# Order of wide and narrow attention units in layer 0 of a two-layer token backbone

### What does this kernel compute?

```
# neighbourhood attention: latent queries, then context queries
s = concatenate([s_win + bias, s_ctx]);  p = softmax(s);  o = p_win @ v + p_ctx @ vc
yc_nat = softmax_attention(nqc, nkc, nvc)                  # layer 0 only
# differential attention: latent over [context ; latent], context over context
a1 = softmax(q1 @ k1.T * scale);  a2 = softmax(q2 @ k2.T * scale)
o = (a1 - lam * a2) @ v
yc_diff = head_rms(diff_core(q1c, q2c, k1c, k2c, dvc, lam), diff_g) * (1 - lam_init)   # layer 0 only
```

### What was edited?

In both attention stages the list of units is no longer in order of the tiles. The wide units go in pairs, and after each pair comes one narrow unit: wide, wide, narrow, and so on to a last narrow unit. In layer 1 the narrow list is empty, and the order is what it was. The steps of the GLA output on VectorE (G_STEPS) and the square root on ScalarE are put at units 1 to 7 in both layers (in layer 0 they were at 5 to 11), the wait for the bias is asked for at the first two wide units by count, and the sums of squares of differential attention go to the column of their tile and head.

```
+def mingled(long, short):
+    out = []
+    for i, x in enumerate(long):
+        out.append(x)
+        if i % 2 and i // 2 < len(short):
+            out.append(short[i // 2])
+    return out
...
-    pairs = [(t, c) for t in range(tq, NT) for c in range(2)]
+    pairs = mingled([(t, c) for t in range(CT, NT) for c in range(2)], [(t, c) for t in range(tq, CT) for c in range(2)])
...
-    first_wide = wide.index(True)
...
-    G_STEPS = range(first_wide + 1, first_wide + 8)
+    G_STEPS = range(1, 8)
...
-                        if p < first_wide + 2:
+                        if sum(wide[:p]) < 2:
...
-    units = [(t, h) for t in range(tq, NT) for h in range(HEADS)]
+    units = mingled([(t, h) for t in range(CT, NT) for h in range(HEADS)], [(t, h) for t in range(tq, CT) for h in range(HEADS)])
...
+                    at = (t - tq) * HEADS + h
                     nc.scalar.activation(sq[:, 0:dv], O[:, u % 2, 0:dv], ACT.Square, scale=factor,
-                                         accum_out=rstat[:, 0, u:u + 1]).then_inc(oev, 1)
+                                         accum_out=rstat[:, 0, at:at + 1]).then_inc(oev, 1)
```

### What did one profiled run look like?

One profiled execution on the slowest core, in us unless ns is written; L12 is line 12 of the kernel. 1 busy time (PEld: TensorE's weight loads), 2 busy tenths in 40 slices (PEclk: granted clock), 3 DMA queues, 4 the chain that ended last, 5 costly groups with the idle time before them and its releaser, 6 DMA issues. The chain is left out here.

```text
span 4955.0 us, 35255 instructions
## 1 busy us (share of the span) xinstructions
PE 2341.1 (47%) x11617; PEld 1107.7 (22%) x11617; DVE 2605.1 (53%) x5995; ACT 439.8 (9%) x915; POOL 2528.9 (51%) x2656
## 2 busy tenths in 40 slices
PE   7996997252062052051154397789425025025025
PEld 3434754110010010010012363465301001001001
DVE  2116569644745745835745600556962762862840
ACT  1005521000000000000000000352100000000000
POOL 1101105566666666666666544020666666666665
PEclk9996898676576576575587698789767567567567
DMA  6840027899999999999999988102999999999998
GB/s 224 259 151 20 2 101 265 328 355 374 371 355 384 356 355 385 356 363 376 356 386 397 359 314 346 46 20 92 357 364 363 382 357 368 380 360 369 377 368 318
DMA packets 450770, 1494.08 MB, mean 302 GB/s; under 512 B 59506, under 2 KB 92230, under 8 KB 443934
## 3 DMA queue, kind: packets, MB, share of 16 engines
q0 software_dynamic: 368640, 1342.34, 71.4%
q1 hardware_dynamic: 45800, 74.83, 4.5%
q10 hardware_dynamic: 36150, 74.65, 4.5%
HBM read 1475.51 MB, written 16.14 MB: 301 GB/s over the span
## 5 line engine op out<-in xcount | busy, mean ns | idle before, releaser
L1736 POOL DMA_INDIRECT experts_U<-in_peer_u_dram,experts_expert x768 | 732.6, 954 | 870.5 <-PE experts_acc L1955 470.9
L2282 DVE CUSTOM_DVE_ANT_0 experts_U<-experts_U,experts_acc 128x1024 f32<-128x1024 f32 x768 | 916.9, 1218 | 151.9 <-issue 123.2
L2282 DVE CUSTOM_DVE_ANT_0 experts_V<-experts_V,experts_acc 128x1024 f32<-128x1024 f32 x512 | 612.3, 1219 | 648.8 <-DMA experts_V<-in_peer_u_dram,experts_expert 487.0
L1743 POOL DMA_INDIRECT experts_V<-in_peer_v_dram,experts_turned x640 | 603.7, 943 | 421.8 <-issue 166.7
L1743 POOL DMA_INDIRECT experts_U<-in_peer_v_dram,experts_turned x640 | 607.4, 949 | 277.7 <-issue 177.6
L2098 PE MATMUL experts_pair<-small,experts_w 128*128 128x128 f32 x10 | 4.8, 475 | 1544.8 <-DVE experts_w L2241 961.8
L2112 PE MATMUL experts_acc<-experts_V,experts_lent 128*32 128x512 f32 x2560 | 494.6, 844 | 331.8 <-DMA experts_V<-in_peer_v_dram,experts_turned 261.5
L2112 PE MATMUL experts_acc<-experts_U,experts_lent 128*32 128x512 f32 x2560 | 473.9, 785 | 298.4 <-DMA experts_U<-in_peer_v_dram,experts_turned 246.3
L1736 POOL DMA_INDIRECT experts_V<-in_peer_u_dram,experts_expert x512 | 479.5, 936 | 211.6 <-issue 112.5
L2098 PEld LDWEIGHTS experts_pair<-small,experts_w 128*128 128x128 f32 x10 | 1.8, 182 | 1547.7 <-DVE experts_w L2241 963.4
L427 PE MATMUL proj_acc<-W,HT 128*128 128x512 f32 (+2 forms) x832 | 327.0, 548 | 3.4 <-DMA W<-in_w_in_dram 1.9
(11 more groups left out here) (272 smaller groups left out, 3000.6 us busy)
## 6 DMA issues: line engine op xcount, KB each, us to landing
proj_ada<-in_ada_w_dram ACTq DMA_DIRECT2D x40, 1024.0 KB, 5.5
W<-in_w_in_dram SPq DMA_DIRECT2D x9, 2048.0 KB, 10.7
experts_U<-in_peer_u_dram,experts_expert POOLq DMA_INDIRECT x768
experts_QT<-in_w_in_dram ACTq DMA_DIRECT2D x12, 960.0 KB
experts_V<-in_peer_v_dram,experts_turned POOLq DMA_INDIRECT x640
experts_U<-in_peer_v_dram,experts_turned POOLq DMA_INDIRECT x640
PR<-in_ada_w_dram SPq DMA_DIRECT2D x8, 1024.0 KB, 17.2
experts_U<-in_w_out_dram SPq DMA_DIRECT2D x4, 2048.0 KB, 11.3
```

The source lines that it names most:

```text
L1736: pool.indirect_dma_start(into, None, u_rows, bass.IndirectOffsetOnAxis(ap=s.expert[:, j % 2, k:k + 1], axis=0)).then_inc(done, 16)
L1743: pool.indirect_dma_start(into, None, v_rows, bass.IndirectOffsetOnAxis(ap=s.turned[:, j % 2, e:e + 1], axis=0)).then_inc(done, 16)
L2282: nc.vector.tensor_tensor_reduce(out=rows, in0=rows, in1=h_bank(), scale=1.0, scalar=0.0, op0=ALU.mult, op1=ALU.add, accum_out=s.dots[:, j ...
```

### How fast was the old version?

| | |
|---|---|
| time, median of 3 runs | 4947.4 us (4946.1 to 4952.26) |
| profiled execution, its own time | 4956.75 us |
| its span | 4955.0 us |
| TensorE busy | 2341.1 us (47%) |
| VectorE busy | 2605.1 us (53%) |
| ScalarE busy | 439.8 us (9%) |
| GpSimd busy | 2528.9 us (51%) |
| neighbourhood stage of layer 0 | about 468 to 551 us of the span |
| differential stage of layer 0 | about 552 to 658 us of the span |
| mean granted TensorE clock, 500 to 508 us, then 508 to 516 us | 0.50, then 0.98 |

### What was predicted before the run?

Differential attention was taken as bound by each unit's VectorE-ScalarE chain plus TensorE's queue behind wide units, neighbourhood attention by TensorE among wide units. +12 and +2 to +3 us gave +15 us, so 4962 us, range 4952 to 4972.

### Faster or slower?

Run time stayed within half a per cent, up by 0.37%.

The kernel became slower: 4976.2 us (21 runs, 4961.28 to 4999.69) against 4956.34 us for the kernel before in as many runs beside it. The ratio is 1.0037, with a 95% interval of 1.0026 to 1.0048, so the change costs about 18 us (4956.34 x 0.0037), between 13 and 24; the two medians lie 19.9 us apart.

The account below looks back on a forecast made before the run.

Parts of the forecast that it names:

- two terms of the sum: Layer 0's attention stages: +12 us for narrow units in differential attention, +2 to +3 us in neighbourhood attention.
- TensorE's queue: Layer 0 differential attention: seven narrow units between wide ones each wait about 1.7 us more for TensorE, +12 us.
- The clock in the middle of the stage: Layer 0 differential attention: the forecast had no term for losing the granted TensorE clock mid-stage.
- the way to the other side: Both layer 0 stages: clock full sooner, slow stretches (some 10 us) go, about 4940 us; faster by over 0.2%, chance 0.06.
- Start and end: Layer 0 differential attention: last narrow unit shortens the end some 2 us; wide start at low clock costs about as much.
- Neighbourhood attention: Layer 0 neighbourhood stage: four narrow units between wide ones cost 4.9 us each, shorter tail returns 3; +2 to +3 us.

### Why was the prediction right in its direction and wrong in its time?

The main cause of the slower time is the mixing of narrow units among wide ones in differential attention: its stage in layer 0 went from 105.8 to 122.1 us, of which about 10 us are waits of VectorE for TensorE's scores at full clock and about 7 us the lower TensorE clock. With all narrow units last and no mixing it took 104.9 us and the kernel 0.9987 of before (0.9973 to 1.0). With differential attention alone mixed, the kernel was slower by a factor of 1.0031, with neighbourhood attention alone mixed by 1.0004, which is no difference.

- **Direction and size of the effect.** Slower by 15 us was forecast, and 18 us (13 to 24) was measured. That the two are so close is luck: two terms of the sum were too large, by about 2 us each, and a third of about 7 us was missing.
- **TensorE's queue: held in kind, 12 us forecast and about 10 measured.** The prediction said that after a wide unit TensorE needs 4.2 us before the next wide scores are there, while a narrow unit's chain takes 2.5, and so put 1.7 us on each of seven narrow units. At full clock the next wide maxima began 3.9 us after the narrow ones, and a narrow unit among its like takes 2.42. A wide, wide, narrow triple took 12.6 us against 11.1 for the same units unmixed: 1.5 us for each narrow unit, an estimated 10 us in all (7 x 1.49 = 10.4). The 4.2 was too large because the first map of the wide scores was whole 1.6 us after their start (624.82 to 626.41) and not 1.9: these eight products took 1.56 us here, and 2.24 in the row that the prediction read. VectorE's wait for scores was 0.8 us over the stage before and 18.7 us after, slow stretches of the clock included. The order in the queue is only part of it: with the wide scores moved ahead of the older outputs, and the clock held up, the triple still took 12.1 us. Half a microsecond was won, 0.65 came back as the second wide unit waited for the outputs that had been moved, and 0.34 is the step from a narrow unit to a wide one, which the kernel before has once as well.
- **The clock in the middle of the stage, put at nothing: it cost 7 us. This is the step that failed.** The prediction let the clock matter at the start of each stage and, as the way to the other side, hoped that it would be full sooner. It charged nothing for losing it later. In the kernel before, the clock was 1.00 from 582 to 650 us; after, it fell to 0.57 to 0.62 for some 4 us behind five of the seven pauses of 0.81 us in which TensorE waits for the probabilities. With two useless products in that pause the clock was 1.00 from 576 us to the last units, six triples took 75.6 us instead of 83.2, and the stage fell from 122.1 to 115.0 us. For the whole kernel the ratio to the kernel before was 1.0015 (1.0002 to 1.0028) with these products and 1.0037 (1.0026 to 1.0048) without, on intervals that overlap. The Trainium skill, in "TensorE: Matmul & The Clock Gate" (A second HAM failure mode: psum-queue depth-cycling), tells of another kernel, in bf16 and cycling through PSUM banks, where frequent short idle times between groups of products made the clock swing between its two levels and cost throughput, although the median product ran at the full one. This trace agrees as to the swing: pauses of under 1 us, the clock between 1.00 and 0.57 by stretches, and 7.1 us won back by filling one pause per triple.
- **Start and end: they were said to about cancel.** All wide first and all narrow last made the stage 0.9 us shorter than before, so this held, as far as one trace can tell: two executions of the old order differ by 1.3 us (105.8 and 104.5). From there 10.4 us for seven narrow units give 115.3, and 115.0 was measured with the clock held up; the rest up to 122.1 is the clock.
- **Neighbourhood attention: +2 to +3 us was forecast, about nothing came.** Each narrow unit was put at 4.9 us. At full clock a triple took 15.3 us (495.83 to 511.16 between its first scores), less two wide ones at 5.53: 4.3 us. Its profiled stage was 2.0 us shorter than before, but one execution can't show that: in the unchanged order it took 84.6 us at a mean clock of 0.74 in one and 75.3 at 0.85 in another. With this stage alone mixed the kernel's ratio was 1.0004, so nothing was left of the 2 to 3 us that can be measured.
- **The absolute time.** 4962 us was named and 4976 measured, outside the range of 4952 to 4972. The forecast started from a median of 3 runs, 4947.4 us; in 21 runs beside the changed kernel the kernel before had 4956.3. These 9 us are half the effect. Either error alone would have stayed within the range: 4956.3 with the 15 us that were forecast is 4971, and 4947.4 with the 18 that were measured is 4966. Both together left it. The range should have been wider for the base, whatever the mechanism.

### What carries over to other kernels?

In a software pipeline like this one, look twice before short units go between long ones: here the short unit's chain left too little time for the work that its long neighbours had left in a shared queue, and more than half of what was moved out of one wait came back in the next. Equal units kept together cost nothing (104.9 us against 105.8). Then look at what the new pauses do to TensorE's clock, not only at their length: here a pause of 0.8 us per 14 us cost 7 us of clock on top of the 10 us of waits, and the cheap test for it was useless work in the pause.

### What did the runs show of the hardware that was not expected?

- Adding 16 matrix products that nothing reads (32 instructions) to the differential stage made it 7.1 us shorter, by keeping the granted clock at full where it had fallen to 0.57.
- The clock doesn't fall behind every such pause. In the changed kernel the triple from 612.25 to 624.82 us has the same idle 0.81 us, and the clock stayed full behind it. With that pause filled and the wide scores ahead of the older outputs it still fell in three triples; TensorE has another pause there, of 0.87 us before the narrow unit's scores, but so it has in the triples that stayed at full clock. What decides between them stays open.
- The same neighbourhood stage in the same order took 84.6 us at a mean clock of 0.74 and 75.3 us at 0.85 in two executions. Behind the first narrow units the clock was up at its first wide ones in the faster execution, while in the slower it fell back to 0.50 for 500 to 508 us.
